# Four score products in a row in a select unit, and the feed forward products dealt out anew

### What does this kernel compute?

```python
def swiglu_ffn(x, w_gu, w_down):
    g, u = jnp.split(x @ w_gu, 2, axis=-1)
    return (jax.nn.silu(g) * u) @ w_down          # D_FF = 2816

def block(args):                                   # 128 queries, all admissible keys s
    s = jax.nn.relu(jnp.einsum('bqhd,bsd->bqhs', qib, k_idx32))   # 8 heads of 64
    score = jnp.einsum('bqh,bqhs->bqs', wb, s)
    score = jnp.where(adm[None], score, -jnp.inf)
    _, idx = lax.top_k(score, 256)
    ...                                            # softmax attention over those keys
```

### What does the change do?

In a select unit the order of the score products is turned: the halves r are the inner loop and the key blocks k the outer one, and both pairs of banks are waited for ahead of the first product. The feed forward products come behind all of them instead of in two parts between; in a unit that also sums over heads, half of them come behind that sum. The numbers dealt out change: 9 instead of 7 behind a wide select unit, 5 instead of 4 behind a narrow one, 4 instead of 5 behind an attention step. The last line is a cost by which the program orders VectorE's instructions.

```diff
--- before.py
+++ after.py
@@ -284,12 +284,12 @@
             qb = 4 * s + t
             main = [("y", t, 0, 0)] if t < 0 and s else []
             if t < 3:
-                main += [("sel", t + 1, b, 7 if width(qb + 1, min(b, 4 * groups(s) - 1) // 4) > 512 else 4)
+                main += [("sel", t + 1, b, 9 if width(qb + 1, min(b, 4 * groups(s) - 1) // 4) > 512 else 5)
                          for b in range(4 * groups(s) + 1)]
             if t < 0:
                 main += [("gA", t, 0, 10), ("gI", t, 0, 10)] + [("gO", t, i, 6 if i < 3 else 34) for i in range(4)] + [("gT", t, 0, 0)]
             else:
-                main += [("att", t, u, 5) for u in range(qb + 1)] + [("pv", t, 0, 4)]
+                main += [("att", t, u, 4) for u in range(qb + 1)] + [("pv", t, 0, 4)]
             want = sum(m[3] for m in main)
             f = min(1.0, q / want) if t < 3 and not dense else 1.0
             done = 0.0
@@ -684,22 +684,23 @@
                                             Ssg[:, 8 * t4 + 4 * r + g, :], rhb[:, 2 * g + r, k:k + cols],
                                             start=r == 0, stop=r == 1, tile_position=(0, 32 * g))
                 ins.then_inc(p_hs, 1)
+                for _ in range(n // 2):
+                    next(feed, None)
+                n -= n // 2
             if b < 4 * groups(s):
 
                 j, g = b // 4, b % 4
                 w = width(qb, j)
-                for r in range(2):
-                    bank = pair(9 * j + 2 * g + r)
-                    for k in range(0, w, 512):
-                        cols = min(512, w - k)
-                        ins = pe.matmul(ps[bank + k // 512][:, 0:cols], qi[half[r], 4 * t4 + g, :, :],
+                bank = [pair(9 * j + 2 * g + r) for r in range(2)]
+                for k in range(0, w, 512):
+                    cols = min(512, w - k)
+                    for r in range(2):
+                        ins = pe.matmul(ps[bank[r] + k // 512][:, 0:cols], qi[half[r], 4 * t4 + g, :, :],
                                         Kix[half[r], j * 1024 + k:j * 1024 + k + cols], start=True, stop=True)
-                    ins.then_inc(p_sc, 1)
-                    for _ in range(n // 2 if r == 0 else n - n // 2):
-                        next(feed, None)
-            else:
-                for _ in range(n):
-                    next(feed, None)
+                        if k + cols == w:
+                            ins.then_inc(p_sc, 1)
+            for _ in range(n):
+                next(feed, None)
 
         def add_mask(u, r, bank):
             return pe.matmul(ps[bank].rearrange("p (h q) -> p h q", h=4)[:, :, half[r]],
@@ -1253,7 +1254,7 @@
                 n += more
                 must = kind == "att" and i == 0
                 start = clock
-                clock += {"sel": max(0.9 + 0.23 * n, 1.7), "att": max(1.2 + 0.23 * n, 1.95), "y": 8.0, "hT": 1.0}.get(
+                clock += {"sel": max(0.6 + 0.23 * n, 1.7), "att": max(1.2 + 0.23 * n, 1.95), "y": 8.0, "hT": 1.0}.get(
                     kind, 0.23 * n + (1.0 if kind[0] == "g" else 0.0))
                 upto = start if kind[0] in "yg" else clock
                 while has_dsa(s) and masks < 4 and selected >= masks and (
```

### Where does the old version spend its time?

The page is one execution under the profiler, slowest core; times in us unless marked ns, Lnnn a source line. Parts: engine busy times, 40 slices in busy tenths (PEclk is TensorE's granted clock), DMA queues, the critical chain, the costliest instruction groups (busy, mean ns, idle before and its releaser), DMA issues.

```text
span 4822.9 us, 78200 instructions; the slowest of 8 cores (4786.2 to 4822.9 us)
## 1 busy us (share of the span) xinstructions
PE 3991.4 (83%) x27705; PEld 1852.7 (38%) x27705; DVE 2350.6 (49%) x4689; ACT 1837.0 (38%) x2433; POOL 700.0 (15%) x548
## 2 busy tenths in 40 slices
PE   7756467798989898989888898988889889989986
PEld 3422242335333533344333533335333344333442
DVE  2223224453655365734765257662576714755522
ACT  1221122223432344434354354644455445455420
POOL 1220231102210221012010210103101012010011
PEclk9978688899999898989999898999999989989998
DMA  8789959744344433343343433434323343311133
GB/s 154 116 154 171 142 160 163 157 158 154 123 127 147 143 123 125 131 152 112 116 139 100 149 112 99 141 103 155 112 91 132 100 135 105 101 54 34 49 114 113
DMA packets 195844, 598.28 MB, mean 124 GB/s; under 512 B 20240, under 2 KB 20240, under 8 KB 195472
## 3 DMA queue, kind: packets, MB, share of 16 engines
q1 hardware_dynamic: 142704, 449.54, 29.0%
q0 software_dynamic: 52768, 143.74, 16.5%
HBM read 636.12 MB, written 83.95 MB: 149 GB/s over the span
## 4 chain that ended last, share of the span: by engine, by line
PE 50%; DVE 17%; ACT 12%; DMA 11%; issue 7%; POOL 1%; another core or an unknown queue 1%; DVEq 0%; ACTq 0%; POOLq 0%; SPq 0%
PE ps L499 8%; PE ps L477 8%; ACT sb_atp L951 7%; PE ps L484 7%; DVE sb_junk L1189 6%; PE ps L695 6%; DMA sb_ring<-wb 6%; PE ps L591 4%; PE ps L738 3%; DMA wb<-ws 3%; PE ps L717 3%; PE ps L705 3%; PE ps L580 2%; DVE sb_junk L1172 2%; PE ps L771 2%
## 5 line engine op out<-in xcount | busy, mean ns | idle before, releaser
L1189 DVE TENSOR_SCALAR_CACHE_REDUCE sb_junk<-sb_acc,sb_small 128x384 uint8<-128x384 f32 (+29 forms) x360 | 915.4, 2543 | 24.0 <-DVE sb_small L1193 1.2
L477 PE MATMUL ps<-sb_xT,sb_ring 128*128 128x512 bf16 x2816 | 758.4, 397 | 132.4 <-DMA sb_ring<-wb 105.6
L951 ACT ACTIVATE sb_atp<-ps 128x1024 bf16<-128x1024 f32 x528 | 540.2, 1023 | 777.0 <-PE ps L705 777.0
L499 PE MATMUL ps<-sb_ring,sb_aT 128*128 128x512 bf16 x2816 | 706.9, 394 | 112.7 <-DVE sb_aT L1038 47.8
L484 PE MATMUL ps<-sb_xT,sb_ring 128*128 128x512 bf16 x2816 | 735.3, 388 | 5.8 <-DVE sb_aT L1038 5.7
L943 ACT ACTIVATE sb_rhb<-ps,sb_wabs 128x1024 bf16<-128x1024 f32 (+7 forms) x640 | 610.6, 964 | 258.6 <-PE ps L695 255.9
L1030 DVE SCALAR_TENSOR_TENSOR sb_gub<-sb_gub,ps 128x512 f32<-128x512 f32 x352 | 241.6, 686 | 695.5 <-ACT sb_gub L836 683.6
L836 ACT ACTIVATE sb_gub<-ps 128x512 f32<-128x512 f32 x352 | 210.6, 598 | 652.7 <-PE ps L477 618.2
L477 PEld LDWEIGHTS ps<-sb_xT,sb_ring 128*128 128x128 bf16 x2816 | 255.5, 100 | 511.5 <-issue 278.4
L499 PEld LDWEIGHTS ps<-sb_ring,sb_aT 128*128 128x128 bf16 x2816 | 255.2, 100 | 472.7 <-issue 216.1
L484 PEld LDWEIGHTS ps<-sb_xT,sb_ring 128*128 128x128 bf16 x2816 | 255.1, 99 | 370.3 <-issue 119.9
(11 more groups left out here) (126 smaller groups left out, 3556.1 us busy)
## 6 DMA issues: line engine op xcount, KB each, us to landing
sb_ring<-wb SPq DMA_DIRECT2D x654, 512.0 KB, 3.7
sb_Vr<-vd SPq DMA_DIRECT2D x272, 260.0 KB, 2.8
wb<-ws POOLq DMA_DIRECT2D x88, 512.0 KB, 48.8
sb_ring<-ws POOLq DMA_DIRECT2D x50, 512.0 KB, 6.5
sb_gb<-lnp POOLq DMA_DIRECT2D x48, 512.0 KB, 6.3
sb_res<-x SPq DMA_DIRECT2D x32, 512.0 KB, 7.3
hs<-sb_res POOLq DMA_DIRECT2D x32, 512.0 KB, 5.7
sb_res<-hs SPq DMA_DIRECT2D x32, 512.0 KB, 8.1
```

Of the source, the lines that this page charges most:

```text
L477: ins = pe.matmul(ps[bg], wv[:, c, 0:128], xT[:, c, :], start=c == 0, stop=c == 7)
L499: ins = pe.matmul(ps[t4], aT[:, fc, t4 * 128:(t4 + 1) * 128], wv[:, i, :], start=fc == 0, stop=fc == NFC - 1)
L951: act.activation(PT[:, u % 2, :], psum[:, 4 * 512:6 * 512], AF.Exp, scale=0.125).then_inc(a_exp, 1)
L1189: mine(dve.tensor_scalar(junk[:, 0:N], a, cc, 0.0, ALU.is_ge, ALU.add, accum_out=cnt))
```

### How fast was the old version?

| what | before |
|---|---|
| time, median of 3 runs | 4856.26 us (4818.27 to 5011.84) |
| the profiled execution's own time, and its span | 4824.42 us, 4822.9 us |
| busy: TensorE, VectorE, ScalarE | 3991.4 (83%), 2350.6 (49%), 1837.0 us (38%) |
| mean granted clock of TensorE, slowest core | 0.914 |
| chain that ended last: PE, DVE, ACT, DMA | 50%, 17%, 12%, 11% |
| score products L695 | x1152, 355.7 us busy |
| feed forward products, down part L499 | x2816, 706.9 us busy |
| relu L943 | x640, 610.6 us busy, mean 964 ns |
| exponential L951 | x528, 540.2 us busy, mean 1023 ns |

### Did it help?

Slower: a run takes 1.0% more time than it did.

| what | before | after |
|---|---|---|
| time, median of 5 runs each (lowest to highest) | 4830.41 us (4818.27 to 5011.84) | 5024.16 us (4883.48 to 5120.19) |
| ratio to before, with its 95% interval | | 1.0104 (1.0054 to 1.0153) |
| the same kernels, measured once more | | 1.0060 (1.0037 to 1.0083) |
| profiled execution: its time, its span | 4824.42, 4822.9 us | 4892.55, 4891.0 us |

The change makes the kernel slower by 0.6 to 1.0%, within 2%. The prediction said 4880 us; the other two runs after took 4883 and 4893 us.

A forecast was written before the change was run, and what follows sets the result against it. The prediction took ScalarE's loop to become the limit of wide select units at full clock, and ScalarE to bound attention steps. Its terms, +45, +50, -25 and -40 us, gave net about +30 us: 4880 us, between 4780 and 4960.

The forecast's parts named there:

- select units that begin with a sum over heads: In 48 units the scores now wait for the copy of 1.02 us: about +1 us each, +50 us.
- a round trip of 3.0 us: Wide select units: first product to first relu 0.70 us, two relus of 1.05 to 1.11, release 0.15; ScalarE's loop becomes the limit.
- The terms for units without a sum: Select units: +45 us for wide ones at full clock, -40 us from pairing where the clock is halved.
- +45 us at full clock: Some 220 wide select units at full clock take +0.2 us each, as ScalarE's loop becomes the limit.
- -40 where the clock is halved: Where the clock is halved TensorE stays the limit, and pairing saves about 1 us in some 40 units.
- a step is the exponential's: Attention steps are bound by ScalarE's exponential; one product fewer behind it shortens nothing at full clock, about 400 products only move.
- The term for moved products: Wide select units take roughly 100 products beyond those that attention gives up: -25 us.
- The rival: TensorE still ends most units; pairing saves about 0.4 us in each of 256, about 4740 us; over 2% faster given 0.17.

### Why was the prediction right?

**Outcome.** Forecast was a small loss, 4880 us after 4856, that is +0.5%; measured were +1.0% (0.5 to 1.5) and, in a second measurement, +0.6% (0.4 to 0.8). Pairing the row halves halved the score products' busy time on TensorE (355.7 to 179.0 us) and still cost time, because it made both pairs of PSUM banks, until then used in turn, a condition of the first product. That 4880 us lies so close to the 4883 and 4893 of two runs is in part luck: the median of 4856 that it starts from stands above the 4824 us of the profiled execution before, and the measured loss, 50 us the first time and 29 the second, is larger than the 24 that were added.

**The main cause is the select units that begin with a sum over heads.** Both halves there wait for ScalarE's copy of the sum, and ScalarE idles 0.83 us behind the copy until new scores come. Forecast was about +1 us in each of 48 units, 50 us; on core 5 the interval with the sum went from 4.23 to 5.27 us, and from 216 to 269 us in all 48. With the old order put back in these units alone, pairing and numbers kept elsewhere, the kernel took 0.997 (0.9955 to 0.9985) of before, where the change took 1.006 and 1.010 in its two measurements, which were others than this one: the order in these units decides the sign. The numbers dealt out add little to it: with the new order and the old numbers the kernel took 1.0057 (1.0004 to 1.0111).

**Wide units become ScalarE's.** A wide unit scores more than 512 keys. Forecast was a round trip of 3.0 us (0.70 to the first relu, two relus, 0.15 to the release); measured was 2.95 or 2.96 where it had been 2.79, whether nine or seven products stood behind it. The Trainium skill has a sentence on this in "TensorEngine Tiling (Array Packing)", section "PSUM Bottleneck": tiling speeds up TensorE but not the emptying of PSUM, which may become the limit after a fourfold speedup. Here it did with the busy time of the scores halved: TensorE's wait for the relu ahead of the scores went from 2.5 to 110.1 us. In "Perfetto Trace Analysis", section "Matmuls", the Trainium skill asks that independent groups of products rotate through PSUM banks so that emptying one overlaps the next; that rotation is what the new order gave up, and the 0.83 us for which ScalarE idles ahead of each pair of relus is its price here.

**The terms for units without a sum were right together, and smaller on the saving side.** Forecast was +45 us at full clock and -40 where the clock is halved, +5 in all. The 216 intervals without a sum in slots 2 to 7 went from 604 to 603 us on core 5, and changed by -1 to +13 us on the four cores of its die. On core 5, wide units at full clock went from 2.77 to 2.97 us in the mean, about +30 us in all; those whose mean granted clock lay below 0.97 gave back about 25 (22 intervals of 4.7 us before, 12 of 4.0 after), and narrow units 6. On core 7 the lowered clock gave back only 13. The saving was sized for some 40 units at half clock; 22 and 16 were found.

**Attention steps give nothing back at full clock.** Forecast was that a step is the exponential's and a product fewer behind it shortens nothing; steps lasted 2.42 us with five and 2.41 with four, and TensorE's wait for the exponential doubled from 91 to 178 us.

**The term for moved products was right in sum and not in kind.** Forecast was -25 us, for roughly 100 products that select units take beyond those that attention gives up. On core 5 the select stretches of slots 2 to 7 took 449 products more and the attention stretches 276 fewer, so some 170 beyond. The stretches that lost them shortened by 30 + 24 us, and the first two attention stretches by 13. But the wait for the mask between a select and an attention stretch grew by 34 and the last stretches by 14, and neither was in the forecast: -19 in all. Moving VectorE's search ahead of its evictions cut the mask's wait by 29 us and brought 38 back as waits for evictions, at 1.009 of before. The last stretches grew by waits for the layer norm of the next slot: in the last attention stretch of slots 3 to 6 TensorE now waits 2.45 to 5.84 us for it, 16.6 us in four waits. The same four stand in the trace of the old order with the new numbers, and none of them in that of before or of the new order with the old numbers.

**The rival fell.** TensorE as the limit of most units, 4740 us, would have needed units that shrink with their products; with seven instead of nine they stayed at 2.96 us.

The sum over slots 2 to 7 on core 5 is +45 (select: +53 in the intervals with a sum, -1 in those without, -8 between a last unit and the last sum) + 34 (mask) - 30 - 24 (stretches between) - 13 + 14 (attention), and +6 in the rest: about +32 us, where the terms of the forecast added up to +30. The first measurement's +1.0%, some 50 us, is more than this; where the rest lies stays open.

### What carries over to other kernels?

Before products are put in a row so that they share the array, ask which buffers the first of them now waits for. If the engine that empties them used to run one buffer while the other filled, the new unit lasts as long as fill, both emptyings and release together, and only work put behind it can be hidden there. Look for the units that have a further step on the same engine (here a copy, in 48 units), and leave them in the old order.

### What did the runs show of the hardware?

Two products on different row halves, into different banks, start within 0.02 us of each other: four of 512 columns hold TensorE for 0.54 us up to the next product (4165.78 to 4166.32), as long as two on one half did before (0.53). TensorE's busy share fell from 83 to 78% while the kernel got slower. And an attention step that is a round trip between TensorE and ScalarE hides a full product of 0.22 us: taking it away moved the step by 0.01 us.
